# Mixture-of-experts layer: w3 split ahead of the units' loop, weight buffers released by halves, the first expert found before the step table, the four transposes of hid ahead of four row transposes

## The chip, the cores and the metric

The kernel runs on one core of a Trainium2 chip. The metric is device time in microseconds (us), the median of several executions. TensorE (PE) multiplies matrices, VectorE (DVE), ScalarE (ACT) and GpSimd (POOL) work on tiles, and SyncE (SP) mainly issues transfers (DMA). Each engine runs its own instructions in the order in which they are written; semaphores tie the engines together.

## The reference

One layer of a decoder: a mixer (mLSTM heads and a chunk MLP) on 2048 prompt tokens and 8 sample tokens, then a mixture of 32 experts, then an embedding gate and a norm. What the change touches is the experts' part. Each token goes to 2 experts:

```python
g_sel = jnp.argmax(g_prob, axis=-1)                    # 1 of 4 groups
top_v, top_i = lax.top_k(e_logits, TOP_K_IN_GROUP)     # 2 of the group's 8 experts
...
def expert_block(args):                                # a block of rows of one expert
    xb, e = args
    return (jax.nn.silu(xb @ w1_l[e]) * (xb @ w3_l[e])) @ w2_l[e]
```

All is float32. w1 and w3 are 1024x512 and w2 is 512x1024, 2 MB each, for each of the 32 experts. How many rows an expert gets follows from the data.

## The kernel before, in words

**Steps and units.** The experts' stage has 32 steps. A step takes one expert and the first 128 rows of it. An expert with more rows has the rest in *units* of 32 rows. The units of the expert of step s+1 are worked in the midst of step s, which is then called *tailed* (`step(s, True)`). `each_step` sets the order: step 0 and, with this data, step 1 are untailed, steps 2 to 25 are 12 pairs of a tailed and an untailed step, 26 to 30 are tailed, and 31, the last, is untailed. There are 25 units, 18 of them in the pairs. Which expert a step takes is found on DVE from the counts (semaphore `rank_steps`), and stands in the table `blk`; `ends_of` holds where pairs and tailed steps end.

**Precision.** A full step multiplies in fp32r in three products: each weight w is split into `w_hi` (ACT copies it, line 2327) and `w_lo` = w - `w_hi` (DVE, line 2426; POOL for the second half of w1, line 2179), and each row x into `x_hi` and `x_lo` (DVE, line 2418). The product is x_hi·w_hi + x_hi·w_lo + x_lo·w_hi. Units multiply the raw float32 weights, in no splits.

**Buffers.** SP loads each weight in two halves of 1 MB: w1 and w3 into `raw13`, w2 into `raw2`, which is part of the tile `shared` (so is the first expert's w1). There is one raw buffer for each of w1, w3, w2, and one `w_hi` and `w_lo` for each. The next expert's weight may be loaded when the split has read the raw one and, if there are units, when these have used it.

**PE's order in a step.** `H1` (w1, 24 matmuls) and `H3` (w3, 24 matmuls), lines 2284 to 2286; then the 8 row transposes of the next expert (line 2224) and 4 transposes of `hid` (line 2301), in the order 4, 1, 4, 3; then `down(0)`, 12 matmuls, lines 2236 to 2238; then `down(1)`, 12 more. In a tailed step the loop over units (`tail`) stands around `down(0)`: a wait for all of the next expert's raw w1 and w3, 64 matmuls on them (line 2255, "UP" below), `down(0)`, a transpose of the unit's `hid_t` (line 2263, "HID" below), row transposes of the next unit, and matmuls on the raw w2.

**DVE's and ACT's order in a step.** DVE splits x (`x_halves(s)`), the two halves of w3 and of w2, computes `hid` and `hidT_lo`, splits the first half of the next w1, and in a tailed step computes `hid_t` of each unit. ACT copies w3's halves first in a step and, in mid-step, takes the tanh of silu (line 2383), which stands once in each step and so marks it in the trace.

**SP's order in a step.** It waits until w3 of step s is split (second half) and loads w3 of s+1; then until w2 of s is split, and loads w2 of s+1; then until `tails_done` of step s (the start of `down(1)`), and loads w1 of s+2.

**Start and end.** Before the stage's block POOL looks up the first expert from the finished table, loads its list of rows (`entry`, line 1980) and gathers the rows (line 1984), and SP looks it up too and loads the first w1 (line 1228). In the last step DVE also computes `choices_rows`, the places of the results, for the stage behind it.

Of the kernel before, what the change touches and what calls it, by code (L numbers as in the profile page):

```python
# [15 lines left out]
I32 = mybir.dt.int32  # L16
ALU = mybir.AluOpType
# [3 lines left out]
P = 128  # L21
D = 1024
# [63 lines left out]
def program(nc, a, o):  # L86
    with ExitStack() as whole:
# [31 lines left out]
        ends_of = keep("ends_of", [P, 4], I32)  # L119
# [29 lines left out]
        with ExitStack() as body:  # L149
# [3 lines left out]
            with ExitStack() as mix_scope:  # L153
# [944 lines left out]
                with ExitStack() as two_scope:  # L1098
# [113 lines left out]
                    with nc.Block() as block:  # L1212
                        @block.sync
                        def _(sp_):
# [112 lines left out]
                            sp_.wait_ge(rank_steps, 30)  # L1327
                            expert = sp_.value_load(blk[0:1, 2, 0:1], min_val=0, max_val=NE - 1)
# [111 lines left out]
                        def _(act):  # L1440
# [109 lines left out]
                            routing_exps(NT, NS)  # L1550
                        @block.vector
                        def _(dve):
# [221 lines left out]
                            tl(4)  # L1774
                            dve.tensor_tensor_scan(others, ones[:, 0:NE], tailed, 0.0, ALU.mult, ALU.add).then_inc(rank_steps, 1)
                            tl(5)
                            TT(among, others, tailed, ALU.subtract).then_inc(rank_steps, 1)
                            TS(at_step[:, 0:1], others[:, NE - 1:NE], 2.0, -1.0, ALU.max, ALU.add).then_inc(rank_steps, 1)
                            TS(at_step[:, 1:2], others[:, NE - 1:NE], -1.0, float(NE), ALU.mult, ALU.add).then_inc(rank_steps, 1)
                            tl(8)  # L1780
                            TT(others, number[:, 0:NE], among, ALU.subtract).then_inc(rank_steps, 1)
                            TS(at_step[:, 1:2], at_step[:, 1:2], 4.0, -3.0, ALU.max, ALU.add).then_inc(rank_steps, 1)
                            tl(10)
                            TT(at_step[:, 2:3], at_step[:, 1:2], at_step[:, 0:1], ALU.min).then_inc(rank_steps, 1)
                            tl(11)
# [3 lines left out]
                            tl(14)  # L1789
# [3 lines left out]
                            TS(at_step[:, 6:7], at_step[:, 6:7], 3.0, None, ALU.add).then_inc(rank_steps, 1)  # L1793
                            tl(18)
# [3 lines left out]
                            tl(21)  # L1798
                            TT(at, at, apart, ALU.subtract).then_inc(rank_steps, 1)
                            tl(22)  # L1800
                            TT(at, at, tailed, ALU.mult).then_inc(rank_steps, 1)
                            tl(23)
                            TT(at, at, apart, ALU.add).then_inc(rank_steps, 1)
                            tl(24)
                            TT(placed[0], at.unsqueeze(1).to_broadcast([P, TABLE, NE]), number[:, :].unsqueeze(2).to_broadcast([P, TABLE, NE]), ALU.is_equal).then_inc(rank_steps, 1)
                            tl(25)
                            TT(placed[1], placed[0], number[:, 0:NE].unsqueeze(1).to_broadcast([P, TABLE, NE]), ALU.mult).then_inc(rank_steps, 1)
                            tl(26)
                            dve.tensor_reduce(step_of[:, 0, :], placed[1], AX, ALU.add).then_inc(rank_steps, 1)
                            tl(27)  # L1810
                            TS(blk[:, 2, :], step_of[:, 0, :], -1.0, 0.0, ALU.add, ALU.max).then_inc(rank_steps, 1)
                            dve.tensor_copy(ends_of[:, 0:3], at_step[:, 4:7]).then_inc(rank_steps, 1)
                            TS(ends_of[:, 3:4], at_step[:, 6:7], -1.0, None, ALU.add).then_inc(rank_steps, 1)
                            tl(30)
                            TT(placed[1], placed[0], tails.unsqueeze(1).to_broadcast([P, TABLE, NE]), ALU.mult).then_inc(rank_steps, 1)
                            TS(step_of[:, 2, :], number[:, :], at_step[:, 6:7], 1.0, ALU.subtract, ALU.is_ge).then_inc(rank_steps, 1)
                            tl(32)
                            dve.tensor_reduce(step_of[:, 1, :], placed[1], AX, ALU.add).then_inc(rank_steps, 1)
                            tl(33)
                            TT(step_of[:, 1, :], step_of[:, 1, :], step_of[:, 2, :], ALU.max).then_inc(rank_steps, 1)  # L1820
                            tl(34)
                            dve.tensor_tensor_scan(step_of[:, 2, :], ones[:, 0:TABLE], step_of[:, 1, :], 0.0, ALU.mult, ALU.add).then_inc(rank_steps, 1)
                            tl(35)
                            TT(step_of[:, 1, :], step_of[:, 2, :], step_of[:, 1, :], ALU.subtract).then_inc(rank_steps, 1)
                            dve.tensor_copy(blk[:, 1, :], step_of[:, 2, :]).then_inc(rank_steps, 1)
                            tl(37)
                            dve.tensor_copy(blk[:, 0, :], step_of[:, 1, :]).then_inc(rank_steps, 1)
                            STT(step_of[:, 0, :], number[:, :], float(P // TAIL), step_of[:, 1, :], ALU.mult, ALU.add).then_inc(rank_steps, 1)
                            TS(seen[:, :], rank32[:, :], float(CAP), float(-P), ALU.mult, ALU.add).then_inc(rank_steps, 1)
                            tl(40)  # L1830
                            TT(placed[1], placed[0], step_of[:, 0, :].unsqueeze(2).to_broadcast([P, TABLE, NE]), ALU.mult).then_inc(rank_steps, 1)
                            tl(41)
                            dve.tensor_reduce(at, placed[1].rearrange("p s e -> p e s"), AX, ALU.add).then_inc(rank_steps, 1)
                            tl(42)
                            STT(seen[:, :], at, float(TAIL), seen[:, :], ALU.mult, ALU.add).then_inc(rank_steps, 1)
                            tl(43)
# [5 lines left out]
                        def _(pool):  # L1842
# [135 lines left out]
                            hold(pool, rank_steps, 30)  # L1978
                            expert = pool.value_load(blk[0:1, 2, 0:1], min_val=0, max_val=NE - 1)
# [17 lines left out]
            with ExitStack() as expert_scope:  # L1997
# [4 lines left out]
                raw2 = shared[:, 0:PART]  # L2002
# [9 lines left out]
                rowbase = eb("rowbase", [P, 2, NTILE])  # L2012
                rows_t = eb("rows_t", [TAIL, D])
# [84 lines left out]
                with nc.Block() as block:  # L2098
                    @block.sync
                    def _(sp_):  # L2100
                        def load(x, m, sems):

                            kc = (KF if m == 2 else KD) // 2
                            into = raw2 if m == 2 else raw13[:, m * PART:(m + 1) * PART]
                            for c in range(2):
                                sp_.dma_start(into[:, c * RH:(c + 1) * RH].rearrange("p (k n) -> p k n", k=kc),
                                              a[("w1", "w3", "w2")[m]][0, bass.ds(x, 1), c * kc * P:(c + 1) * kc * P, :].rearrange(
                                                  "a (k p) n -> p (a k) n", p=P)).then_inc(sems[c], 16)
# [663 lines left out]
```

## Time and profile before

| what | value |
|---|---|
| time, median of 3 runs (lowest to highest) | 2272.65 us (2269.64 to 2274.97) |
| the profiled execution: its time, its span | 2279.43 us, 2277.8 us |
| mean granted TensorE clock | 0.959 of full speed |
| PE busy | 2070.6 us (91%) |
| DVE, ACT, POOL busy | 1449.4, 954.0, 616.6 us (64%, 42%, 27%) |
| DMA | 404.62 MB, mean 178 GB/s over the span |

The span is the stretch from the first to the last event of the profiled execution; the device time lies around it and is 1.6 us longer. PE's busy share is a mean over stages, and a matmul at half clock counts as busy for twice as long. The experts' stage takes from about 1050 to 1990 us.

### The profile page before, as it was taken

The page shows a single profiled execution, that of the slowest core. Times are in us where ns is not written, and L with a number is a line of the kernel's source. Part 1 is how long each engine was busy: PE and PEld are TensorE (multiplying, and loading weights), DVE is VectorE, ACT ScalarE, POOL GpSimd, SP SyncE. Part 2 cuts the span into 40 slices and gives each one's busy share as a digit, 9 for nine tenths or more (in the row PEclk, how much of TensorE's full clock was granted, in tenths as well). Part 3 has the DMA queues.
Part 4 walks back from the last instruction along what each step waited for, and adds up shares of the span by engine and source line. Part 5 has one row for each costly group of instructions (what it writes and reads, how often), then busy time and mean ns, then how long its engine had stood idle before and what let it go on. Part 6 is the DMA issues. An engine that isn't in the chain of part 4 may idle for free. (4 is left out here: it accounts for less than half of the span.)

```text
span 2277.8 us, 36186 instructions
## 1 busy us (share of the span) xinstructions
PE 2070.6 (91%) x11832; PEld 1641.3 (72%) x11833; DVE 1449.4 (64%) x2831; ACT 954.0 (42%) x1547; POOL 616.6 (27%) x612
## 2 busy tenths in 40 slices
PE   6999999999899999992888888998888899789998
PEld 5878888888788888881666666666666666567775
DVE  5788788888566665556666655555566644745554
ACT  4434344444422222321655555555555554523332
POOL 1121110111333333331334323333334313033332
PEclk9999999999999999995899999999999999999999
DMA  7113322242643333322888877777788856644431
GB/s 228 60 64 118 117 91 95 108 163 96 203 102 115 120 120 129 116 71 99 314 290 302 296 255 244 247 261 246 248 300 297 289 202 225 223 163 142 157 136 51
DMA packets 160047, 404.62 MB, mean 178 GB/s; under 512 B 18999, under 2 KB 25711, under 8 KB 159602
## 3 DMA queue, kind: packets, MB, share of 16 engines
q1 hardware_dynamic: 138582, 346.87, 43.3%
q0 software_dynamic: 13504, 37.08, 5.4%
q10 hardware_dynamic: 7908, 20.06, 2.2%
q8 instruction: 23, 0.38, 0.1%
q14 instruction: 30, 0.25, 0.0%
HBM read 333.78 MB, written 88.36 MB: 185 GB/s over the span
## 5 line engine op out<-in xcount | busy, mean ns | idle before, releaser
L2426 DVE TENSOR_TENSOR w_lo<-raw,w_hi 128x2048 fp32r<-128x2048 f32 x99 | 276.1, 2817 | 123.5 <-ACT w_hi L2327 123.4
L249 PE MATMUL bank<-w_hi,mix_x 128*128 128x512 f32 x816 | 334.1, 409 | 10.2 <-DVE w_lo L232 4.3
L251 PE MATMUL bank<-w_hi,mix_x 128*128 128x512 f32 x816 | 324.2, 397 | 0.0
L250 PE MATMUL bank<-w_lo,mix_x 128*128 128x512 f32 x816 | 322.9, 396 | 0.0
L2327 ACT ACTIVATE w_hi<-raw 128x2048 fp32r<-128x2048 f32 x130 | 243.6, 1917 | 49.2 <-issue 26.7
L2284 PE MATMUL bank<-w_hi,x_pair 128*128 128x512 f32 x512 | 202.4, 395 | 13.3 <-DVE x_pair L2418 8.7
L2179 POOL TENSOR_TENSOR w_lo<-raw,w_hi 128x2048 fp32r<-128x2048 f32 x31 | 141.3, 4557 | 259.9 <-ACT w_hi L2327 259.8
L2285 PE MATMUL bank<-w_lo,x_pair 128*128 128x512 f32 x512 | 200.3, 391 | 0.0
L2286 PE MATMUL bank<-w_hi,x_pair 128*128 128x512 f32 x512 | 200.2, 391 | 0.0
L249 PEld LDWEIGHTS bank<-w_hi,mix_x 128*128 128x128 f32 x816 | 156.9, 192 | 42.5 <-issue 4.8
L251 PEld LDWEIGHTS bank<-w_hi,mix_x 128*128 128x128 f32 x816 | 156.3, 192 | 34.8
L250 PEld LDWEIGHTS bank<-w_lo,mix_x 128*128 128x128 f32 x816 | 157.4, 193 | 30.2
L2255 PE MATMUL bank<-raw,xT_t 128*32 128x256 f32 x1600 | 116.6, 456 | 54.2 <-DMA raw<-in_w 54.2
L2426 DVE TENSOR_TENSOR w_lo<-shared,w_hi 128x2048 fp32r<-128x2048 f32 x66 | 148.3, 2288 | 26.0 <-ACT w_hi L2327 24.4
L2236 PE MATMUL bank<-w_hi,hidT_hi 128*128 128x512 f32 x288 | 122.1, 424 | 36.1 <-DVE hidT_lo L2470 19.0
L263 POOL TENSOR_SCALAR stat<-stat 128x4 f32<-128x4 f32 (+3 forms) x67 | 13.5, 202 | 517.7 <-ACT junk L728 273.2
L2255 PEld LDWEIGHTS bank<-raw,xT_t 128*32 128x32 f32 x1600 | 60.8, 130 | 104.3 <-issue 83.1
L2327 ACT ACTIVATE w_hi<-shared 128x2048 fp32r<-128x2048 f32 x66 | 122.7, 1911 | 9.5 <-DMA shared<-in_w 9.5
L2284 PEld LDWEIGHTS bank<-w_hi,x_pair 128*128 128x128 f32 x512 | 96.7, 189 | 39.9 <-DVE w_lo L2426 11.0
L2641 PE MATMUL bank<-w_hi,hT_hi 128*128 128x512 f32 x272 | 113.8, 418 | 2.0 <-DVE hT_lo L2714 2.0
L2238 PE MATMUL bank<-w_hi,hidT_lo 128*128 128x512 f32 x288 | 114.8, 399 | 0.0
L2237 PE MATMUL bank<-w_lo,hidT_hi 128*128 128x512 f32 x288 | 114.6, 398 | 0.0
(367 smaller groups left out, 4252.5 us busy)
## 6 DMA issues: line engine op xcount, KB each, us to landing
raw<-in_w SPq DMA_DIRECT2D x126, 1024.0 KB, 8.9
shared<-in_w SPq DMA_DIRECT2D x66, 1024.0 KB, 10.2
y_dram<-in_x_prompt SPq DMA_DIRECT2D x12, 1472.0 KB, 7.0
xT_dram<-mix_x SPq DMA_DIRECT2D x34, 512.0 KB, 3.5
mix_x<-xT_dram SPq DMA_DIRECT2D x34, 512.0 KB, 4.5
y_dram<-y_sb ACTq DMA_DIRECT2D x32, 512.0 KB, 5.5
shared<-in_w_in SPq DMA_DIRECT2D x24, 512.0 KB, 6.8
small<-in_x_prompt SPq DMA_DIRECT2D x16, 512.0 KB
```

The lines of the kernel that those rows point to most:

```text
L249: pe.matmul(bank[:, :], x_hi[:, k, :], wh[:, k, :], start=(k == 0), stop=False)
L250: pe.matmul(bank[:, :], x_hi[:, k, :], wl[:, k, :], start=False, stop=False)
L251: ins = pe.matmul(bank[:, :], x_lo[:, k, :], wh[:, k, :], start=False, stop=(k == KD - 1))
L2179: pool.tensor_tensor(w_lo[0][:, cols], raw_of(s, 0)[:, cols], w_hi[0][:, cols].bitcast(F32), ALU.subtract).then_inc(w1_lo, 1)
L2236: begun = pe.matmul(Y[n][:, :], hidT_hi[:, k, :], wh[:, k, cols], start=(k == 0), stop=False)
L2238: return begun, pe.matmul(Y[n][:, :], hidT_lo[:, k, :], wh[:, k, cols], start=False, stop=(k == KF - 1))
L2255: ins = pe.matmul(UP_T[q * TAIL:(q + 1) * TAIL, :].rearrange("p (m n) -> p m n", m=2), xT_t[:, k, :], w13[:, :, k, q * P:(q + 1) * P], sta ...
L2284: pe.matmul(bank[:, :], x_hi[:, k, :], wh[:, k, :], start=(k == 0), stop=False)
L2285: pe.matmul(bank[:, :], x_hi[:, k, :], wl[:, k, :], start=False, stop=False)
L2286: ins = pe.matmul(bank[:, :], x_lo[:, k, :], wh[:, k, :], start=False, stop=(k == KD - 1))
L2327: return act.activation(out, in_, ACT.Copy)
L2426: dve.tensor_tensor(w_lo[m][:, cols], raw_of(s, m)[:, cols], w_hi[m][:, cols].bitcast(F32), ALU.subtract).then_inc(signal, 1)
```

## The change

1. **The first expert at once.** The step table is computed with one product less: expert number and units are packed in one number (64 times the units plus the expert). Ahead of the table three small DVE operations find the first untailed expert into `ends_of[4]`. POOL and SP look it up after `rank_steps` 8 in place of 30; SP also waits for `entry_loaded` before the first w1 load. ACT copies the first half of that w1 before the block begins. Part of the table's work (7 DVE operations, `rows_of_steps`) goes into step 0, ahead of its w2 split. At the block's start SP loads w3 of step 0 before it reads more of the tables; the engines read the loop bounds after their first work.
2. **w3's split one place earlier.** ACT copies w3 of step s+1 in step s, ahead of the units' loop; DVE splits x and the first half of w3 of s+1 ahead of the loop, and the second half behind it.
3. **Releases by halves.** SP's order in a step is now w2 of s+1, w1 of s+2, w3 of s+2, each half behind the split of that half. In a tailed step w1 waits for `tails_done`, in an untailed one only for the splits of w1. `raw2` is a tile of its own.
4. **PE's order.** The 8 row and 4 hid transposes stand as 4, 4, 4. PE waits for w_lo by halves within H1 and H3, and for `hidT_lo` by parts within `down(0)`. Only tailed steps wait for the next w1 split before `down(1)`.
5. **The last step** splits both column halves of the gate's weight in itself, and SP loads them earlier.

```diff
@@ SP
+                        def step(s, tailed, last=False):
+                            x1 = expert_at(sp_, s + 1)
                             for c in range(2):
...
+                                wait_lo(sp_, s, 2, c)
+                                load(x1, 2, c)
+                            x2 = None if last else expert_at(sp_, s + 2)
+                            if tailed:
+                                sp_.wait_ge(tails_done, s + 1)
+                            for m in range(2):
+                                for c in range(2):
+                                    if m or not tailed:
+                                        wait_lo(sp_, s + 1, m, c)
+                                    if last:
+                                        load_gate(m, c)
+                                    else:
+                                        load(x2, m, c)
...
-                            wait_lo(sp_, s, 1, 1)
-                            load(x1, 1, raw_loaded[1])
-                            wait_lo(sp_, s, 2, 1)
-                            load(x1, 2, raw_loaded[2])
-                            x2 = expert_at(sp_, s + 2) if more else None
-                            sp_.wait_ge(tails_done, s + 1)
-                            if more:
-                                load(x2, 0, raw_next)
@@ SP and POOL, before the block
-                            sp_.wait_ge(rank_steps, 30)
-                            expert = sp_.value_load(blk[0:1, 2, 0:1], min_val=0, max_val=NE - 1)
+                            sp_.wait_ge(rank_steps, 8)
+                            expert = sp_.value_load(ends_of[0:1, 4:5], min_val=0, max_val=NE - 1)
+                            sp_.wait_ge(entry_loaded, 16)
...
-                            hold(pool, rank_steps, 30)
+                            hold(pool, rank_steps, 8)
@@ PE
+                        def down_first(s):
+                            ready_down(s)
+                            for k in range(KF):
+                                if k < 2:
+                                    pe.wait_ge(hidT_lo_ready, 2 * s + 1 + k)
+                                down(0, k)
...
+                            if not last:
+                                transposes(s + 1, 0)
...
                             for n in range(2):
-                                if not last:
-                                    transposes(s + 1, n)
...
                                 ins.then_inc(hid_tp, 1)
+                            if not last:
+                                transposes(s + 1, 1)
...
-                            if not last:
+                            if tailed:
                                 for c in range(2):
                                     wait_lo(pe, s + 1, 0, c)
@@ ACT
                         def step(s, tailed, last=False):
-                            split(s, 1)
...
                             if not last:
                                 x_halves(s + 1)
+                            split(s + 1, 1)
                             if tailed:
@@ DVE
                         def step(s, tailed, last=False):
-                            x_halves(s)
...
-                            split(s, 1)
+                            if first_step(s):
+                                rows_of_steps()
                             split(s, 2)
...
-                            else:
-                                split(s + 1, 0, (0,))
+                            split(s + 1, 0, (0,))
+                            x_halves(s + 1)
+                            split(s + 1, 1, (0,))
                             if tailed:
                                 with dve.Fori(first, end) as i:
                                     tail(i)
-
+                            split(s + 1, 1, (1,))
```

DVE in a tailed step, before, from `hidT_lo` on. `w_lo0` and `w_lo1` are the splits of w1 and w3, the two operations into `up` are those of a unit (the second one is `hid_t`), `L2477` is the units' loop.

```order
L2470 TENSOR_TENSOR hidT_lo<-bank7,hidT_hi 128x384
L2425 ISA
L2426 TENSOR_TENSOR w_lo0<-raw13,w_hi0 128x2048
L2477 UNCONDITIONAL_BRANCH
L2477 ISA
L2431 SCALAR_TENSOR_TENSOR up<-tanh_h,bank2 128x128
L2433 SCALAR_TENSOR_TENSOR up<-up,bank2 128x128
...
L2418 TENSOR_TENSOR x_pair<-bank0,x_pair 128x512
L2417 REGISTER_ALU
L2418 TENSOR_TENSOR x_pair<-bank1,x_pair 128x512
...
L2426 TENSOR_TENSOR w_lo1<-raw13,w_hi1 128x2048
```

DVE at the same place, after the change:

```order
L2504 TENSOR_TENSOR hidT_lo<-bank7,hidT_hi 128x384
L2443 ISA
L2444 TENSOR_TENSOR w_lo0<-raw13,w_hi0 128x2048
L2435 ISA
L2436 TENSOR_TENSOR x_pair<-bank0,x_pair 128x512
L2435 REGISTER_ALU
L2436 TENSOR_TENSOR x_pair<-bank1,x_pair 128x512
L2443 REGISTER_ALU
L2444 TENSOR_TENSOR w_lo1<-raw13,w_hi1 128x2048
...
L2449 SCALAR_TENSOR_TENSOR up<-tanh_h,bank2 128x128
L2451 SCALAR_TENSOR_TENSOR up<-up,bank2 128x128
...
L2444 TENSOR_TENSOR w_lo1<-raw13,w_hi1 128x2048
```

Two x operations and one half of w3 now stand between the w1 half and the unit's two operations; the other half of w3 stands behind the loop.

PE in an untailed step, before, after the last matmul of H3 (the rows of `shared` are those of the next expert):

```order
L2224 MATMUL bank<-ident,shared 128x128 x3
L2301 MATMUL bank<-ident,hid 128x128 [waits hid_ready,t_x_in]
L2224 MATMUL bank<-ident,shared 128x128 [waits rows_loaded]
L2224 MATMUL bank<-ident,shared 128x128 x3
L2301 MATMUL bank<-ident,hid 128x128 [waits hid_ready]
L2301 MATMUL bank<-ident,hid 128x128 x2
L2236 MATMUL bank<-w_hi,hidT_hi 128x512 [waits hidT_lo_ready,c_silu]
```

PE at the same place, after the change:

```order
L2237 MATMUL bank<-ident,shared 128x128 x3
L2317 MATMUL bank<-ident,hid 128x128 [waits hid_ready,t_x_in]
L2317 MATMUL bank<-ident,hid 128x128 [waits hid_ready]
L2317 MATMUL bank<-ident,hid 128x128 x2
L2237 MATMUL bank<-ident,shared 128x128 [waits rows_loaded]
L2237 MATMUL bank<-ident,shared 128x128 x3
L2249 MATMUL bank<-w_hi,hidT_hi 128x512 [waits hidT_lo_ready,c_silu]
```

Four row transposes now stand between the last transpose of hid and the first matmul of `down(0)`, which waits for what DVE makes of that transpose.

SP in the body of its loop, before:

```order
L2106 DMA raw13<-in_w3 128x4x512
L2106 ISA
L2106 DMA raw13<-in_w3 128x4x512
L2096 REGISTER_ALU
L2106 DMA shared<-in_w2 128x2x1024 x2
L2037 ISA
L2037 TENSOR_LOAD blk
L2037 ISA x2
L2124 REGISTER_ALU
L2106 ISA
L2106 DMA raw13<-in_w1 128x4x512
```

SP in a tailed step, after the change:

```order
L2110 DMA raw2<-in_w2 128x2x1024
L2042 ISA
L2042 TENSOR_LOAD blk
L2042 ISA x2
L2127 REGISTER_ALU
L2110 ISA
L2110 DMA raw13<-in_w1 128x4x512
L2110 ISA
L2110 DMA raw13<-in_w1 128x4x512
L2101 ISA
L2110 DMA raw13<-in_w3 128x4x512
L2101 REGISTER_ALU
L2110 DMA raw13<-in_w3 128x4x512
```

The load of w3 has moved from the head of a step's list to its end, behind w1's, and it is that of step s+2, a step ahead of its place before.

## Rows read from the trace of the kernel before

**Rows 1.** Windows, ACT's tanh line 2383 alone, first H1 matmul of step 2 to step 26's

```profile
1132.50:1799.80 667.30, 14.31 (x24) 0.97 0.77 271
```

**Rows 2.** Waits in the same window: engine, line, releaser; total, times, longest

```profile
PE bank L2255 <- DMA raw<-in_w: 40.2, 12, 3.7
...
PE bank L2236 <- DVE w_lo L2426: 16.4, 12, 1.4
PE bank L2236 <- DVE hidT_lo L2470: 15.2, 12, 1.3
```

**Rows 3.** Timeline of PE, one pair with one unit; last row from step 26

```profile
1226.44 0.60 PE L2224 MATMUL bank<-ident,shared 128*128 128x128 f32 x4
...
1236.64 0.39 PE L2284 MATMUL bank<-w_hi,x_pair 128*128 128x512 f32 x1
...
1247.52 0.60 PE L2224 MATMUL bank<-ident,shared 128*128 128x128 f32 x4
...
1252.65 5.35 PE L2255 MATMUL bank<-raw,xT_t 128*32 128x256 f32 x64 [3.42 <-DMA raw<-in_w]
...
1260.82 0.27 PE L2263 MATMUL bank<-ident,up 128*128 128x128 f32 x1
...
1266.36 0.39 PE L2284 MATMUL bank<-w_hi,x_pair 128*128 128x512 f32 x1
...
1277.96 0.60 PE L2224 MATMUL bank<-ident,shared 128*128 128x128 f32 x4
...
1857.52 3.64 PE L2255 MATMUL bank<-raw,xT_t 128*32 128x256 f32 x64
```

**Rows 4.** Timeline of DVE, POOL and SP's queue in the same pair

```profile
1229.17 4.47 DVE L2426 TENSOR_TENSOR w_lo<-raw,w_hi 128x2048 fp32r<-128x2048 f32 x1
1233.57 1.27 DVE L2418 TENSOR_TENSOR x_pair<-bank,x_pair 128x512 fp32r<-128x512 f32 x2
1234.77 4.48 DVE L2426 TENSOR_TENSOR w_lo<-raw,w_hi 128x2048 fp32r<-128x2048 f32 x2
1258.37 0.29 DVE L2431 SCALAR_TENSOR_TENSOR up<-tanh_h,bank 128x128 f32<-128x128 f32 x1 [3.42 <-ACT tanh_h L2347]
...
1226.92 4.57 POOL L2179 TENSOR_TENSOR w_lo<-raw,w_hi 128x2048 fp32r<-128x2048 f32 x1 [18.09 <-ACT w_hi L2327]
...
1234.43 6.21 SPq L2106 DMA_DIRECT2D raw<-in_w  x4
```

**Rows 5.** Windows, all engines (PE, PEld, DVE, ACT, POOL), granted clock, DMA share, GB/s

```profile
1236.00:1257.00 21.00, 17.57 (x116) 13.07 (x118) 14.54 (x10) 10.28 (x10) 10.67 (x4) 0.92 0.99 354
1253.00:1257.00 4.00, 4.00 (x52) 2.10 (x48) 1.94 (x1) 0.00 (x0) 2.81 (x1) 0.58 0.99 351
1845.00:1848.50 3.50, 0.36 (x4) 0.13 (x2) 2.81 (x3) 1.47 (x3) 0.00 (x0) 1.00 1.04 408
```

**Rows 6.** Timeline of the stage's start, PE, POOL and SP's queue

```profile
1054.46 1.05 SPq L1228 DMA_DIRECT2D shared<-in_w  x2
1055.04 0.63 POOL L1980 DMA_DIRECT2D entry<-list_dram  x1 [7.80 <-DVE step_of L1816]
1071.32 2.81 SPq L2106 DMA_DIRECT2D raw<-in_w  x4
1080.71 0.80 PE L2284 MATMUL bank<-w_hi,x_pair 128*128 128x512 f32 x1 [8.70 <-DVE x_pair L2418]
```

**Rows 7.** Waits of PE in the window 1799.8 to 1990, steps 26 to 31

```profile
PE bank L2255 <- DMA raw<-in_w: 14.0, 5, 4.7
```

**Rows 8.** Timeline of the last step, PE, DVE and ACT

```profile
1973.46 0.18 DVE L2438 TENSOR_SCALAR rowbase<-lead 128x34 f32<-128x34 f32 x1
...
1978.94 1.01 PE L2301 MATMUL bank<-ident,hid 128*128 128x128 f32 x4 [4.17 <-DVE hid L2466]
1981.21 0.76 PE L2236 MATMUL bank<-w_hi,hidT_hi 128*128 128x512 f32 x1 [1.27 <-DVE hidT_lo L2470]
...
1989.58 0.60 ACT L2327 ACTIVATE y_sb<-bank 128x512 f32<-128x512 f32 x1 [1.86 <-PE bank L2238]
```

More of the change, by code:

```diff
@@ new lines, in _ @@
+                        x0 = expert_at(sp_, 0)
+                        for c in range(2):
+                            load(x0, 1, c)
+                        x1 = expert_at(sp_, 1)
+                        for c in range(2):
+                            load(x0, 2, c)
+                        for c in range(2):
+                            load(x1, 0, c)
+                        for c in range(2):
+                            wait_lo(sp_, 0, 1, c)
+                            load(x1, 1, c)
+                        pairs, tails = bounds(sp_)[0:2]
@@ L2141, in _ @@
+                        near_end = sp_.value_load(ends_of[0:1, 3:4], min_val=NE - 2, max_val=NE + 1)
+                        step(0, False)
+                        with sp_.Fori(1, pairs) as s:
+                            step(s, False)
+                        with sp_.Fori(pairs, tails, 2) as s:
                             step(s, True)
-                        step(late_one, False)
-                        wait_lo(sp_, end, 1, 1)
-                        load_gate(1)
-                        sp_.wait_ge(tails_done, end + 1)
+                            step(s + 1, False)
@@ L2257, in tail @@
                             ins.then_inc(t_up_mm, 1)
-                            ready_down(s)
-                            for k in range(KF):
-                                down(0, k)
+                            down_first(s)
                             pe.wait_ge(t_rows, 16 * i + 32)
@@ L2306, in step @@
                             else:
-                                ready_down(s)
-                                for k in range(KF):
-                                    down(0, k)
-                            if not last:
+                                down_first(s)
+                            if tailed:
                                 for c in range(2):
@@ L2336, in tail_x, with split @@
                             copy(xT_t[:, :, :], X_T.rearrange("p (k n) -> p k n", k=KD)).then_inc(t_x_in, 1)
-                        def split(s, m):
-                            for c in range(2):
+                        def split(s, m, halves=(0, 1)):
+                            for c in halves:
                                 act.wait_ge(*raw_in(s, m, c))
```

178 lines of the change are left out of this document (92 added, 86 removed).

## The prediction

> **What bounds the kernel now.** Of the views I read the windows by stage first. The experts' stage takes some 940 of the 2277.8 us, and its 24 steps 2 to 25 take 667.3 [rows 1], 55.6 for a pair of a tailed and an untailed step. DMA is busy there for 0.77 at 271 GB/s, so transfers have room on the mean, and PE sets the time with its gaps. The chain of waits of that stretch tells which gaps: PE waits 40.2 us for raw weights ahead of UP, once in each pair (3.35), 16.4 for the split of the next w1 (1.37 a pair) and 15.2 for `hidT_lo` (1.27 a pair) [rows 2]. Third, the timeline of one pair with one unit [rows 3]. From the row transposes of its untailed step (1226.44) to those of the next untailed step (1277.96) it takes 51.5, the 4 that the mean pair has more being further units. I cut it in four. *a*: untailed row transposes to the next H1, 1236.64 - 1226.44 = 10.20. *b*: H1 of the tailed step to its row transposes, 10.88. *c*: these to HID, 1260.82 - 1247.52 = 13.30. *d*: H1 of the untailed step to its row transposes, 1277.96 - 1266.36 = 11.60. What lies between HID and that H1 (5.54) is not touched.
>
> **The untailed half, a and d.** H1 and H3 are 48 matmuls in *b* and *d* alike; *d* is 0.72 longer because H3 waits there for the split of w3, which stands behind x's in DVE's queue. With that split ahead of the units' loop (first half) and just behind it (second), it is done when H3 starts: *d* becomes 10.88. In *a* both PE waits go away if their causes do: 10.20 - 1.27 - 1.37 = 7.56. The wait for `hidT_lo` is covered by the four row transposes now behind hid's last one (0.60 by their row); the transposes go on before `down(0)` needs anything, and I leave 0.25 of it. The wait for w1's split is removed from untailed steps, and what takes its place is the wait for x_lo at the next H1. That is DVE's: today its half of w1 takes 4.47, because POOL's half runs beside it to 1231.49; alone the same operation would take half of the 4.48 which two take, 2.24. x's halves follow and end at 1234.84, 8.4 behind the row transposes [rows 4]. If that stayed, *a* would be 8.4, gain 1.8. But ACT's copies of w3 leave the head of the step, its tanh comes earlier, and with it its copies of w1, on which POOL's half waits; I put that at 1.4 earlier, so x_lo at some 7.0, and PE's own 7.8 decides. *a* and *d* together: 21.80 now, 10.88 + 7.8 = 18.7 then, gain 3.1, with x_lo late 2.5. I take 3.0, for 12 pairs **36**. The DVE work moved ahead (two operations of 2.24) is hidden by H1 and H3, 10.9 in which DVE has only w2's split and hid; without that cover it would cost 4.5 a step.
>
> **The tailed half, c.** Three chains lead to HID, counted from the row transposes.
>
> PE's: 1.7 to 2.1 to the point where UP could start (1252.65 - 3.42 - 1247.52 = 1.7), UP 3.64 at full clock, 2.82 from UP's end to HID: 8.2 to 8.6. Now UP takes 5.35, since the clock granted in 1253 to 1257, behind the wait of 3.42, is 0.58 of 2.4 GHz, thus the lower of the two levels for most of it [rows 3, 5].
>
> DVE's: it begins w1's half 2.7 after the row transposes (1229.17). Today it then stands idle until the unit's tanh, 3.42 [rows 4]. After the change, x's halves (1.27) and half of w3 (2.24) stand ahead of the unit's two operations (0.29 each), and HID waits for these. 2.7 + 2.24 + 1.27 + 2.24 + 0.6 = 9.1, or 11.3 if w1's half takes 4.47 beside POOL. I take 10.5, since POOL starts later than DVE in that step and overlaps in part.
>
> The transfers': from the start of `down(1)` of one tailed step, where SP may issue the first w1, until the last raw w3 before the next UP, five weights of 2.1 MB pass, and some 1.8 MB of rows in and out: 12.3 MB. In 1236 to 1257, with a DMA share of 0.99, 354 GB/s were moved, so 34.8 us, and I add 2 until the first bytes come: 36.8. PE wants that w3 at 2.8 (`down(1)`) + 18.7 + 10.9 + 2.1 = 34.5. PE would wait 2.3, and HID would come at 2.1 + 2.3 + 3.64 + 2.82 = 10.9. If the clock falls in that wait as it does now, it is 1.7 more, 12.5. In a short window 408 GB/s were moved [rows 5]; at that rate it takes 32.1 and PE doesn't wait.
>
> Releases by halves are what lets these transfers start: today one issue of SP covers four loads from 1234.43 on, 2.6 after w1 could have gone [rows 4]. So *c* becomes 10.0 to 12.5, gain 0.8 to 3.3; I take 10.9 and 2.4, for 12 pairs **29**.
>
> The Trainium skill, "DMA: Bandwidth & Descriptors", section "Where 436 GB/s comes from", says that for transfers between HBM and SBUF the HBM side binds, at about 358 GB/s per core. The window of 21 us with 354 agrees, the one of 3.5 us with 408 does not. By the page 12.3 MB take an estimated 34.4 us, the wait before UP stays at about 2 in each pair, and the rule speaks for the second case below.
>
> **Start.** The entry load waits 7.80 for DVE's table, and the first w1 goes at 1054.46. w3 is issued at 1071.32, behind the table reads, and the first H1 starts at 1080.71, after 8.70 of waiting for x_lo [rows 6]. After the change the entry's list is loaded some 4 earlier with empty queues, but w1 waits for it, so w1 hardly moves, and its first half and ACT's copy end the block before. What is saved is behind that: table reads ahead of w3's issue (1071.32 to about 1063), DVE's x behind w1's second half. I put the first H1 at about 1066, 14.7 earlier. Against it stand seven small DVE operations in step 0, ahead of w2's split, and the second w1 behind w2. I take **15**; at least 5 (the table's share of the 7.80), at most 20 (7.80 and 8.70 and the issue).
>
> **End.** Five tailed steps wait 14.0 for raw weights [rows 7], 2.8 each, and gain as in *c*: 2.1 each, 10.5. In the last step PE waits 4.17 for hid, because DVE began the places (`choices_rows`, 1973.46) behind the late splits. With w3 split in the step before, these lie beside H1 and H3. The 24 matmuls behind take 1989.58 - 1981.21 = 8.4, at full clock twice 2.82, so 2.8 come back, and 0.9 of the 1.27 [rows 8]: 7.9. Sum **18**, from 8 (the last step alone) to 22 (14.0 + 7.9).
>
> The added tile and halved issues cost nothing on PE's path: issues of SP take about 1 for two [rows 6], on a queue that mostly waits.
>
> **Sum.** 36 + 29 + 15 + 18 = 98. The profiled execution took 2279.4, so 2181; it lies 6.8 above the median, and on the median of 2272.65 the same 98 give **2175**.
>
> **The rivals.**
>
> *Transfers keep the pair* (the change does not do what it says for w3): the raw w3 of the next step lands as late as before relative to PE, since a shorter pair asks for the same bytes in less time. For it: 34.8 against 34.5, with nothing to spare, and gathers and stores share the queues. Against it: 0.77 on the mean. *c* gains 0.8: 12 x (3.0 + 0.8) = 46, start 10, end 8: 64, thus 2209.
>
> *The start gives little*: the first step is held by the second w1, now behind w2, and by the seven operations. The start gives 5 and the end 13: 83, thus about 2190.
>
> *More than forecast*: transfers at about 400, no wait before UP, start 20: 12 x 6.4 + 20 + 22 = 119, thus 2154.
>
> *Slower: hid_t behind w3's half on DVE.* In a tailed step HID would come at 2.7 + 4.47 + 1.27 + 4.48 + 0.6 = 13.5 if POOL's w1 half lay beside both splits; 0.2 worse than 13.30, and the sum would then be 36 + 15 + 8 - 3 = 56, thus 2217. It turns the whole into a loss only if HID comes more than 3.5 later than now in all 17 tailed steps ((36 + 15 + 8) / 17), 16.8 behind the row transposes, for which DVE's w3 half would have to wait for a raw w3 that lands some 3 later than today; then about 2280.
>
> **How the numbers follow.** Forecast 0.55, transfers 0.25, little start 0.10, more 0.07, slower 0.03. Runs of before lie within 0.2% (5 us), which is what a measurement can tell from no change. Faster by more than that: 0.95, within: 0.02, slower: 0.03. The range runs from 2152 (the largest gain) to 2212 (transfers keep the pair, its 2209 with 3 less at the start).
>
> **What would show it.** In the changed kernel's trace: from tanh to tanh over a one-unit pair 46 in place of 51.5; no wait of PE for the w1 split in untailed steps, and under 0.4 for `hidT_lo`; UP's wait for raw weights down from 3.35 to about 2 a pair, and UP itself 3.64 in most pairs; HID at 10.5 to 11 behind the row transposes; the first H1 at about 1066; no wait of 4.17 in the last step. If UP's wait is unchanged, the transfers' case holds. If HID waits for DVE while raw weights have long landed, it is the queue on DVE. I would be wrong most of all by an H1 that waits for x_lo, or by a start that is held by something which these rows don't show.

## The result, and the profile after

The changed kernel takes **2258.01 us** (median of 8 runs, 2252.40 to 2265.84), the kernel before 2273.26 beside it: a ratio of 0.9938, 95% interval 0.9922 to 0.9953. That is 0.6% faster, 15 us of the 98 forecast, and outside the range of 2152 to 2212. The profiled execution took 2257.2 us, its span is 2255.6, against 2277.8 before, 22.2 less. Where these went is told by the starts of the tanh that marks each step:

| stretch | before | after | gain | forecast |
|---|---|---|---|---|
| start of the span to the tanh of step 0 | 1096.1 | 1077.0 | 19.1 | 15 (with the row below) |
| step 0 to step 2 | 42.0 | 43.4 | -1.4 | |
| step 2 to step 26, 12 pairs | 667.3 | 666.0 | 1.3 | 65 |
| step 26 to step 31, five tailed steps | 165.3 | 167.9 | -2.6 | 10.5 |
| step 31 to the end of the span | 307.1 | 301.3 | 5.8 | 7.9 |

Some 3.4 of the 19.1 lie ahead of the change: POOL's last scatter into the list was issued at 1046.37 before and at 1042.94 after. So the start gave what was forecast, the last step most of it, and the pairs, the largest term, gave nothing. The windows of the 24 steps 2 to 25 of the changed kernel (tanh line alone, as [rows 1]), and PE's waits in them (as [rows 2]):

```profile
1114.68:1780.63 665.95, 14.38 (x24) 0.95 0.76 272
```

```profile
PE bank L2274 <- DMA raw<-in_w: 41.6, 12, 4.5
PE bank L2301 <- DVE x_pair L2436: 17.9, 13, 1.9
PE bank L2249 <- DVE hidT_lo L2504: 0.2, 1, 0.2
```

Two waits of PE are gone as forecast, for `hidT_lo` and for the split of w1. The one for raw weights ahead of UP is as long as before (41.6 against 40.2), and a new one has come: H1 waits for x_lo (the second line; 13 waits, since the window holds those of step 2 and of step 26). The same pair as in [rows 3] on PE:

```profile
1228.89 0.60 PE L2237 MATMUL bank<-ident,shared 128*128 128x128 f32 x4
...
1234.43 6.17 PE L2274 MATMUL bank<-raw,xT_t 128*32 128x256 f32 x64 [3.48 <-DMA raw<-in_w]
...
1243.41 0.27 PE L2280 MATMUL bank<-ident,up 128*128 128x128 f32 x1
...
1246.09 0.50 PE L2249 MATMUL bank<-w_hi,hidT_hi 128*128 128x512 f32 x1
...
1248.95 0.39 PE L2301 MATMUL bank<-w_hi,x_pair 128*128 128x512 f32 x1
...
1259.84 0.60 PE L2237 MATMUL bank<-ident,shared 128*128 128x128 f32 x4
...
1268.64 0.49 PE L2301 MATMUL bank<-w_hi,x_pair 128*128 128x512 f32 x1 [0.95 <-DVE x_pair L2436]
...
1279.65 0.60 PE L2237 MATMUL bank<-ident,shared 128*128 128x128 f32 x4
```

By the prediction's cuts this pair has *a* 8.80, *b* 11.01, *c* 14.52, *d* 10.89, and 5.54 between HID and H1 as before; it falls by 0.76, from 51.52 to 50.76. It is one of the better ones. The same cuts as means of all 12 pairs, read from the same rows of PE:

| cut | before | after | forecast |
|---|---|---|---|
| *a*, untailed row transposes to H1 | 10.13 | 9.28 | 7.8 |
| *b*, H1 to tailed row transposes | 10.89 | 11.29 | 10.88 |
| *c*, tailed row transposes to HID | 13.12 | 14.09 | 10.9 |
| *d*, H1 to untailed row transposes | 11.38 | 10.89 | 10.88 |

What *a* and *d* give is taken back by *b* and *c*.

Why does the raw w3 come so late? Here are the other engines around the end of that untailed step, where the loads for the next UP (at 1285.2) are released:

```profile
1262.49 4.82 DVE L2444 TENSOR_TENSOR w_lo<-raw,w_hi 128x2048 fp32r<-128x2048 f32 x1
1267.23 1.27 DVE L2436 TENSOR_TENSOR x_pair<-bank,x_pair 128x512 fp32r<-128x512 f32 x2
1268.43 8.88 DVE L2444 TENSOR_TENSOR w_lo<-raw,w_hi 128x2048 fp32r<-128x2048 f32 x4
...
1258.45 1.92 ACT L2345 ACTIVATE w_hi<-raw 128x2048 fp32r<-128x2048 f32 x1 [1.46 <-DMA raw<-in_w]
...
1260.56 4.60 POOL L2192 TENSOR_TENSOR w_lo<-raw,w_hi 128x2048 fp32r<-128x2048 f32 x1 [18.31 <-ACT w_hi L2345]
...
1267.49 1.04 SPq L2110 DMA_DIRECT2D raw<-in_w  x2
...
1270.73 0.37 SPq L2110 DMA_DIRECT2D raw<-in_w  x1
1272.94 2.72 SPq L2110 DMA_DIRECT2D raw<-in_w  x2
```

DVE splits w1 only behind `hidT_lo`, and for 4.82 in place of 2.29, since POOL's half runs to 1265.16 beside it. x's halves and w3's split queue behind. So SP's two issues of the next w1 (the row at 1267.49) are out at 1268.5, and the halves of w3 follow at 1270.73 and 1272.94, the second of them the first issue in the last row. This half lands 12.1 later, at 1285.0. The windows (columns as [rows 5]) show transfers that idle, then run at full rate, and the clock in UP:

```profile
1262.00:1266.00 4.00, 3.96 (x18) 2.95 (x17) 3.98 (x2) 4.00 (x4) 3.85 (x2) 1.00 1.03 408
1266.00:1270.00 4.00, 3.05 (x14) 2.22 (x13) 4.00 (x4) 3.38 (x4) 2.74 (x2) 1.00 0.55 183
...
1274.00:1278.00 4.00, 4.00 (x19) 3.34 (x18) 3.91 (x3) 2.40 (x2) 1.21 (x1) 1.00 1.03 400
```

```profile
1234.43:1240.53 6.10, 6.10 (x64) 2.77 (x65) 5.84 (x4) 1.71 (x1) 3.16 (x2) 0.58 0.98 365
```

### The profile page after: what moved, and what is told of

Its sections match the earlier page's. It is cut to its first block and busy times, and to the rows that moved or that the text cites. A ratio compares the mean times of both kernels' runs of the same rounds, so it can differ in the third digit from the quotient of the medians.

```text
span 2255.6 us, 36291 instructions
## 1 busy us (share of the span) xinstructions
PE 2078.8 (92%) x11832; PEld 1640.7 (73%) x11833; DVE 1473.0 (65%) x2839; ACT 959.6 (43%) x1547; POOL 620.8 (28%) x612
## 5 line engine op out<-in xcount | busy, mean ns | idle before, releaser
L2444 DVE TENSOR_TENSOR w_lo<-raw,w_hi 128x2048 fp32r<-128x2048 f32 x163 | 446.3, 2768 | 126.7 <-ACT w_hi L2345 126.7
L2345 ACT ACTIVATE w_hi<-raw 128x2048 fp32r<-128x2048 f32 x194 | 365.7, 1912 | 76.1 <-DMA raw<-in_w 75.8
L2274 PE MATMUL bank<-raw,xT_t 128*32 128x256 f32 x1600 | 125.1, 481 | 58.2 <-DMA raw<-in_w 58.2
L263 POOL TENSOR_SCALAR stat<-stat 128x4 f32<-128x4 f32 (+3 forms) x67 | 13.5, 202 | 515.6 <-ACT junk L728 271.3
L2301 PEld LDWEIGHTS bank<-w_hi,x_pair 128*128 128x128 f32 x512 | 97.6, 191 | 45.8 <-issue 23.3
L877 DVE SCALAR_TENSOR_TENSOR qkT<-qkin,cwt,qkT 128x128 f32<-128x128 f32 x384 | 110.3, 349 | 3.4
L2303 PEld LDWEIGHTS bank<-w_hi,x_pair 128*128 128x128 f32 x512 | 97.4, 190 | 20.7
## 6 DMA issues: line engine op xcount, KB each, us to landing
raw<-in_w SPq DMA_DIRECT2D x190, 1024.0 KB, 12.4
```

The lines of the kernel that those rows point to most:

```text
L2274: ins = pe.matmul(UP_T[q * TAIL:(q + 1) * TAIL, :].rearrange("p (m n) -> p m n", m=2), xT_t[:, k, :], w13[:, :, k, q * P:(q + 1) * P], sta ...
L2301: pe.matmul(bank[:, :], x_hi[:, k, :], wh[:, k, :], start=(k == 0), stop=False)
L2303: ins = pe.matmul(bank[:, :], x_lo[:, k, :], wh[:, k, :], start=False, stop=(k == KD - 1))
L2345: return act.activation(out, in_, ACT.Copy)
L2444: dve.tensor_tensor(w_lo[m][:, cols], raw_of(s, m)[:, cols], w_hi[m][:, cols].bitcast(F32), ALU.subtract).then_inc(signal, 1)
```

## The experiments

Each kernel is the changed one with the edit shown, unless said otherwise, and its ratio is to the kernel before, to be read against the changed kernel's 0.9938 [0.9922, 0.9953]. Two theories stood against each other at first: *bytes* (the pair is a loop of a fixed number of bytes) and *split* (the loads for UP are released late, by DVE's split of w1).

**Release by the last UP.**

```diff
-                                sp_.wait_ge(tails_done, s + 1)
+                                sp_.wait_ge(t_up_mm, entry_of(sp_, 1, s + 1, MAXT, 1))
...
-                                    if m or not tailed:
-                                        wait_lo(sp_, s + 1, m, c)
+                                    wait_lo(sp_, s + 1, m, c)
```

> The changed kernel, but in a tailed step SP releases the raw w1 (then w3) when the last unit's UP matmuls are done, not at the start of down(1): some 5.5 us earlier (UP ends 1240.6, down(1) begins 1246.1). Theory 'bytes': a pair is one loop of 12.65 MB from that release to the raw w3 of the next UP, so the loop starts 5.5 earlier, PE's wait of 3.5 ahead of UP goes, UP runs at full clock (2.5 less): 12 pairs x 6 = 72, with the end about 90 faster than the changed kernel, near 2170. Theory 'split': in a pair the last transfer before UP is released by DVE's split of w1 in the untailed step, behind hidT_lo, and not by the units; then the wait before UP stays at about 3.5 in pairs, only the five tailed steps of the end gain about 3 each: 10 to 25 faster, near 2240.

Measured 2220.69, ratio 0.9768 [0.9736, 0.9800]: 37 faster than the changed kernel, between the theories. The pairs fall from 666.0 to 642.9 and the five tailed steps of the end from 167.9 to 156.1. In pairs PE's wait ahead of UP stays (3.2 to 4.2 each), which *bytes* excludes; what goes is H1's wait for x_lo (17.9 in the pairs of the changed kernel, 0.4 here). The raw w1 lands earlier, so ACT's copy, POOL's half and DVE's blocked half are done earlier: a link of the *split* chain that I had not priced.

**DVE splits w1's first half between `up` and `hid`.**

```diff
                             dve.wait_ge(up_done, s + 1)
+                            if not last:
+                                split(s + 1, 0, (0,))
                             dve.wait_ge(h3_mm, s + 1)
...
-                            split(s + 1, 0, (0,))
                             x_halves(s + 1)
```

> The changed kernel, but DVE splits the first half of the next w1 between its two operations up and hid, where it now stands idle for 3.4 us, and not behind hidT_lo. The same bytes are loaded. Theory 'split': the next w1 is released up to 8 us earlier, w3 about 3 earlier, x_lo comes earlier too: the wait before UP (3.5 a pair) and the wait of H1 for x_lo (1.3 a pair) go, UP runs at full clock: 40 to 85 faster than the changed kernel, 2175 to 2220. Theory 'bytes': the loop of 12.65 MB stays, so the wait before UP takes up whatever PE saves: at most 16 faster, 2242 or more.

Measured 2222.21, ratio 0.9776 [0.9739, 0.9813]: 36 faster, just short of the 40 to 85 that *split* had given and far from the 16 of *bytes*. The pairs fall to 621.3, with the same bytes. That is *split*, though the wait ahead of UP didn't go: 30.5 of 41.6 are left in the pairs. From step 0 to step 2 it is 4.8 slower, since hid waited 8.42 there for a split whose w1 lands late.

**Both.**

> Both edits: release behind the last UP, and the split of w1's first half between up and hid. Theory 'split': pairs fall from 50.8 to about 44 (no wait before UP, UP at full clock 3.64, no wait of H1), 12 x 7 = 84, the end 20: about 100 faster than the changed kernel, near 2155. Theory 'bytes': no more than the release alone gives.

Measured 2150.46, ratio 0.9456 [0.9428, 0.9484]: 108 faster than the changed kernel, more than the sum of the two (73). The rows show where: in the pairs UP and the wait ahead of it take 91 and 42 in the changed kernel, 89 and 44 with the first edit, 81 and 31 with the second, and 66 and 3 with both, so the wait and the low clock behind it go only with both. A one-unit pair takes 43.3 to 44.7 (43.3 to 43.7 is the sum of the prediction's terms for PE alone: 7.8, 10.88, 8.2 to 8.6, 10.88 and 5.54), and of 17 waits ahead of UP 5 are left, 5.1 in all.

**Half the bytes of w2.** SP loads one of the two blocks of each half of w2.

> The changed kernel with half the bytes of each w2 load behind the first (1 MB less a step; that half of w2 keeps the first expert's values, so the results are not the reference's). Theory 'bytes': 1.05 MB less in the loop of 12.65 at 332 GB/s is 3.2 us a pair, and with it part of the clock's loss: 40 to 60 faster than the changed kernel, near 2210. Theory 'split': w2 is loaded well ahead and isn't in the chain from the split of w1 to UP: 0 to 15 faster, 2243 to 2258.

Measured 2255.42, ratio 0.9911 [0.9878, 0.9945]: 3 below the changed kernel, and the two intervals overlap. 1 MB less in each step is worth nothing that these runs can tell from noise, where *bytes* had 40 to 60. This refutes *bytes* for the loop as a whole; w1, w3 and rows in the burst behind 1268.5 still need their 12 to 16 us.

**The same, with step 0 left alone.** Both edits, but `if not last and not first_step(s)` around the early split.

> The kernel with both edits, except that step 0 keeps the split of w1's first half behind hidT_lo (there the second w1 lands late, and hid waited for that split: the step 2 tanh came 10 us later than in the changed kernel). If that wait is the cause, this is about 10 faster than with both edits throughout: 2140, from 2136 to 2147. If the 10 us came from the start itself (it varies by some us from run to run), it stays at 2150.

Measured 2147.92, ratio 0.9444 [0.9425, 0.9462]. Only 2.5 better, not 10. Step 0 to step 2 takes 41.6 in place of 48.2, but the first pair takes 49.6 in place of 43.6, with a wait of 3.52 ahead of its UP: the delay had only moved. The expectation failed.

```profile
1222.06 3.66 PE L2273 MATMUL bank<-raw,xT_t 128*32 128x256 f32 x64
```

```profile
1242.13 2.29 DVE L2443 TENSOR_TENSOR w_lo<-raw,w_hi 128x2048 fp32r<-128x2048 f32 x1 [0.35 <-ACT w_hi L2344]
1245.14 0.75 DVE L2501 SCALAR_TENSOR_TENSOR hid<-up,bank 128x128 f32<-128x128 f32 x2 [0.71 <-PE bank L2302]
```

In this kernel (PE, then DVE) UP follows the transposes with no wait and takes 3.66, and the split of w1 fits into the time in which DVE waited for H3.

**w3's split at the start of the next step again**, once in the changed kernel and once in the one just told:

```diff
                         def step(s, tailed, last=False):
...
+                            else:
+                                x_halves(s)
+                                split(s, 1)
                             split(s, 2)
...
-                            x_halves(s + 1)
-                            split(s + 1, 1, (0,))
                             if tailed:
                                 with dve.Fori(first, end) as i:
                                     tail(i)
-                            split(s + 1, 1, (1,))
```

(and ACT's copies of w3 likewise). In an untailed step nothing stands between the two places, so the edit changes tailed steps alone.

> The changed kernel with x's and w3's split at the start of the next step again (DVE and ACT). Theory 'split': H3 of the untailed step waits 0.7 again, so its row transposes and with them the split of w1, which releases the next transfers, come 0.7 later: 12 x 0.7, 5 to 12 slower than the changed kernel. If w3 ahead of the loop held up hid_t and with it HID, it is faster by up to 12.

In the changed kernel: 2251.11, ratio 0.9906 [0.9890, 0.9923]; 7 faster without this part; the five tailed steps of the end are 4.4 faster in the trace. The *split* theory had it 5 to 12 slower; the intervals meet, so I read no more from it than that the part gains nothing there.

> The kernel of the run before with one part of the change undone: x's and w3's split on DVE, and ACT's copy of w3, stand at the start of the next step again. Only tailed steps differ by it, since in untailed ones nothing stands between. Theory 'the waits on transfers swallowed the rest, and without them PE sets the time': H3 of the untailed step waits for w3's split again, 0.7 us, and H1 may wait for x: 12 x 0.7 to 12 x 2, so 8 to 25 slower than that kernel. Rival 'this part is worth nothing anyway, hid_t behind w3 on DVE costs what H3 gains': within 4.

In the kernel with both edits: 2196.13, ratio 0.9652 [0.9632, 0.9672], 48 slower, more than either bound of the expectation. PE now waits for hid in 17 steps:

```profile
PE bank L2316 <- DVE hid L2506: 38.6, 17, 4.9
```

```profile
1242.65 9.07 DVE L2445 TENSOR_TENSOR w_lo<-raw,w_hi 128x2048 fp32r<-128x2048 f32 x4 [7.51 <-ACT w_hi L2344]
1251.64 0.68 DVE L2499 SCALAR_TENSOR_TENSOR up<-tanh_h,bank 128x512 f32<-128x512 f32 x1
1252.45 2.29 DVE L2445 TENSOR_TENSOR w_lo<-raw,w_hi 128x2048 fp32r<-128x2048 f32 x1
1254.66 0.74 DVE L2506 SCALAR_TENSOR_TENSOR hid<-up,bank 128x128 f32<-128x128 f32 x2
```

The four splits of w3 and w2 (9.07) begin only at 1242.65, after 7.51 of waiting for ACT's copy of w3, which this edit moves as well, and push `up`, w1's split and `hid` behind the end of H3. Moving w3 ahead, on both engines, makes the room into which w1's split then goes; which of the two engines counts more, this run doesn't tell.

**PE's old order of transposes** (4, 1, 4, 3), in the changed kernel and in the one with both edits:

> The changed kernel with PE's old order of transposes and nothing else. Theory 'transfers released late set the pair, and the wait before UP takes what PE saves': the same as the changed kernel within 4 (2254 to 2262), though the same edit costs 12 to 17 where the transfers are out of the way. If the transposes' gain counted in the changed kernel, it is 12 to 17 slower, 2270 or more.

> The kernel with both edits (step 0 as before) with PE's old order of transposes, 4, 1, 4, 3. Theory 'PE sets the time now': the wait for hidT_lo, 1.0 to 1.3 in each of 12 untailed steps and in the first and last, is back: 12 to 17 slower than the kernel without this. Rival: the wait is covered by something else, for example H1 waits for x_lo until the same moment: within 4.

Measured 2257.83, ratio 0.9933 [0.9911, 0.9954], and 2145.53, ratio 0.9430 [0.9412, 0.9448] against 0.9444 without this edit. The first fits, the second doesn't: the order is worth nothing even where PE sets the time. The wait for `hidT_lo`, 15.2 before [rows 2], is 2.6 in the 12 pairs of the second kernel, where `down(0)` waits for its parts one by one. So it went with the wait by parts, as far as these runs show (none takes that out by itself). The new order saves those 2.6 and pays as much elsewhere: with fewer row transposes ahead of them, PE idles 3.3 in front of hid's transposes in the pairs, and 0.0 with the old order.

**PE kept busy.** 24 transposes of a constant (0.12 each) on PE ahead of each units' loop, in the changed kernel and in the one before:

```diff
                             if tailed:
+                                for _ in range(24):
+                                    pe.transpose(H1[:, 0:P], ident[:, :], ident[:, :])
                                 with pe.Fori(first, end) as i:
                                     tail(i, s)
```

> The changed kernel with 24 more transposes of a constant on PE in each tailed step, ahead of the units' loop, into a bank that UP writes over (3.6 us at 0.15 each, as long as the wait for the raw weights). Theory 'the idle wait lowers the clock': UP goes from 6.1 to 3.64 at an unchanged end of the wait, 2.4 in 12 pairs and some of it in 5 tailed steps: 30 to 40 faster, near 2223. Rival 'the clock falls for something else that happens there': UP stays at 6 and the time at 2258, or the added work makes it later.

> The kernel before, without the change, with the same 24 transposes of a constant on PE ahead of each units' loop. Its UP waits as long (3.35 a pair) and takes 5.35. If the idle wait lowers the clock there as in the changed kernel, UP falls to 3.65: its 116.6 us of the profile's page to about 93, so 20 to 24 faster than before, near 2250: more than the whole change gave. If the changed kernel's loss of clock was its own, nothing.

Measured 2228.85, ratio 0.9810 [0.9794, 0.9826], 29 faster than the changed kernel; and 2253.82, ratio 0.9913 [0.9887, 0.9938], 21 faster than the kernel before, more than the 15 of the whole change. All UP matmuls together, in the changed kernel, in it with PE busy, and in the kernel before with PE busy:

```profile
L2274 PE MATMUL bank<-raw,xT_t 128*32 128x256 f32 x1600 | 125.1, 481 | 58.2 <-DMA raw<-in_w 58.2
```

```profile
L2274 PE MATMUL bank<-raw,xT_t 128*32 128x256 f32 x1600 | 92.9, 385 | 17.0 <-DMA raw<-in_w 17.0
```

```profile
L2255 PE MATMUL bank<-raw,xT_t 128*32 128x256 f32 x1600 | 91.3, 380 | 9.3 <-DMA raw<-in_w 9.2
```

The 1600 matmuls take 32 less in the changed kernel, and 25 less in the one before (116.6 on its page). In the same pair as above, UP's window has a granted clock of 1.00 in place of 0.58:

```profile
1229.64:1233.23 3.59, 3.59 (x64) 2.05 (x64) 3.59 (x4) 1.72 (x1) 3.08 (x2) 1.00 1.02 408
```

What PE idles ahead of UP is paid twice, once as the wait and once as the lower clock behind it.

**The first expert from the finished table.** SP and POOL wait for `rank_steps` 41 in place of 8 and look it up in `blk`.

> The changed kernel, but POOL and SP find the first expert from the finished table again (rank_steps 41 in place of 8), with the rest of the new start as it is. The entry's load waited 7.8 for the table before and 2.8 in the changed kernel. If the early lookup is worth that, 5 to 7 slower than the changed kernel: 2263 to 2265. If it made the whole gain of the start, 15 slower: 2273. If w1 (which now waits for that list) isn't late anyway, 0.

Measured 2265.47, ratio 0.9969 [0.9954, 0.9984]: 7 slower than the changed kernel. The traces agree. From POOL's last scatter to the tanh of step 0 it is 49.8 before the change and 34.1 behind it (33.0 to 34.2 in all eleven kernels with the new start), and 40.3 here. So the early lookup gives some 6 to 7 of the start's 15.7. The rest should be the block's start, w3 issued ahead of the table reads and ACT's copy of w1 ahead of the block, which no run takes apart.

## Why the prediction was wrong, point by point

**Start: right.** Forecast 15. The first H1 came at 1063.77 (forecast 1066), and 19.1 less 3.4 ahead of the change less 1.4 behind it is 14.3. The way was the forecast one as well: counted from that scatter, w3 is issued 17.6 later in place of 25.0, while the first w1 moves by 2.0 only.

**Last step: right in kind, a little short.** 5.8 of 7.9. PE's wait for hid fell from 4.17 to 1.48, and the 24 matmuls run at the lower clock for a part of their time still.

**The transfers' chain: the step that failed.** The prediction let five weights pass at 354 GB/s from the start of `down(1)` to the last raw w3, 36.8, and asked how long the bytes take; from this it had a wait of 2.3 ahead of UP, a UP of 3.64 and *c* at 10.9. The trace has 38.9 (1246.1 to 1285.0), only 2 more, but not for the reason given: half of w2's bytes less changed nothing, and the same bytes released earlier gave 36. The time is that of a chain: the untailed step's row transposes, `hidT_lo`, DVE's split of w1, SP's issue 8.7 behind these transposes, then a burst at full rate of w1, w3 and the rows beside them, 16.5. I had read the order in which DVE splits and priced each operation, and didn't follow which of them SP waits for before the last load.

That load was not released any earlier by the change. The means of the 12 pairs, from the untailed step's row transposes on:

| kernel | last half of w3 issued | UP starts |
|---|---|---|
| before | 13.5 | 26.1 |
| changed | 13.6 | 26.1 |
| half the bytes of w2 | 13.9 | 26.2 |
| release by the last UP | 11.6 | 24.3 |
| w1's split early | 10.0 | 23.1 |
| both | 9.5 | 20.7 |

In an untailed step there is no units' loop to go ahead of: DVE does w1's half, x and w3 in the same order before and after, and w3's load follows. The prediction took the SPq row of [rows 4] for one issue that covers four loads and that halves would split. The row merges four issues, w1 at 1234.43 and 1234.99 and then w3, behind its split, at

```profile
1239.41 0.39 SPq L2106 DMA_DIRECT2D raw<-in_w  x1
```

```profile
1239.98 0.66 SPq L2106 DMA_DIRECT2D raw<-in_w  x1
```

So the last one came 13.5 behind the row transposes at 1226.44, and it waits for the same split after the change. Nor could all of w1 have gone 2.6 earlier: POOL's half was split at 1231.49, but DVE's at 1233.64, 0.8 ahead of the issue.

**Adding up: the second error.** 36 for *a* and *d* were added to *c*'s gain as if each came alone. In a pair that is held by that chain, they don't shorten it. From the row transposes to UP the mean pair has 26.1 before and after: *a* saves 0.85, and *b* loses 0.40 of it (12.6 in two pairs, whose H1 begins at a granted clock of 0.57 behind its wait), 0.35 goes among the transposes ahead of UP, and 0.12 makes the wait there longer. From UP to the next row transposes it has 29.5 before and after: *d* saves 0.50, and the first UP takes 5.76 in place of 5.27, at the lower clock. Also, *d* had less to give than forecast: the 0.72 stood in the pairs with one unit alone, and the five others had 11.05 in place of 11.60. The experiments show both sides. In the changed kernel two of its parts, PE's order and w3's place, can be taken out for nothing; with the chain shortened by two edits a one-unit pair falls to 43.3, below the 46 of the forecast.

**The clock: mis-sized.** I saw UP at 0.58 and forecast 3.64 because I expected a shorter wait; the wait stayed, UP took 6.1 in the pair shown and 5.76 in the mean, and 2.1 of the 3.2 by which the mean *c* missed is this. PE kept busy gave 29 back. The Trainium skill, "TensorE: Matmul & The Clock Gate", Part 1, calls the throttled state the default, which activity releases. The traces agree: with 24 transposes of no use ahead of it, UP has 1.00 granted where 0.58 was.

**x_lo: mis-sized.** *a* was forecast at 7.8 and is 9.28 in the mean (8.8 in the pair shown), with H1 waiting for x_lo 17.9 in the pairs; where that wait is gone (the release by the last UP), *a* is 7.7. The forecast of PE's own part was right, and it named an H1 that waits for x_lo as its likeliest error. I expected POOL's half of w1 to start 1.4 earlier, but it waits for ACT's second copy, which waits for the raw half (1.46), and DVE's half is held up by it. The Trainium skill, "SBUF — State Buffer", section "Who interferes with whom", states that of a DVE operation with two inputs in SBUF and a GpSimd operation that reads SBUF the later one blocks until the first ends. The trace agrees: from DVE's start at 1262.49 to POOL's end at 1265.16 are 2.67, and 2.29 on top make 4.96; 4.82 was measured.

**The rivals.** "Transfers keep the pair" named the right place and the sign in the profile (an unchanged wait ahead of UP), but not the cause (bytes), and its 2209 left the 36 of *a* and *d* in. "Slower by `hid_t` behind w3's half" did not come about: HID follows UP's end by 2.81, as before.

**What stays open.** The five tailed steps of the end are 2.6 slower. Their waits for raw weights are 16.6 (14.0 before) and their UP 34.2 (31.6); with w3's split behind the loop they are 12.5 and 31.5, and 4.4 comes back. What releases those loads later, I have not followed. Nor does any run take apart the burst itself, 12.4 from the last issue to the landing before and 12.3 after.

## What to carry to other kernels

Before an engine's savings are added up, follow the wait that ends last back to what released it, across queues: here from UP to the transfer, from the transfer to SP's wait, from this to one DVE operation that stood behind two others. If that chain is not shortened, savings elsewhere turn into other waits or into time at the lower clock. Once it is, a part that was worth nothing can count (w3's split: 48), and another can still be worth nothing (the order of transposes). Check also that a merged row of issues is one issue before building on it. And a wait on TensorE costs twice where the next matmuls start at the lower clock; here filling it with matmuls of no use was a cheap remedy, and a test of what the clock costs.

## What was not expected of the hardware

24 transposes of no use in each of 17 steps, about 2.8 us a step, made the kernel before 21 us faster and the changed one 29. And transfers moved 400 to 408 GB/s in several windows of 4 us (1254 to 1266, 1274 to 1278 in the changed kernel), well above the mean of 354 that the prediction took for the limit.
